# Prompt attention and stream attention merged into one stage of 18 turns

## The edit

Both attentions go through one loop. In turn t the prompt item t is scored; in odd turns a stream is scored and the stream before it is multiplied with its values, in even turns a stream's probabilities are transposed. The prompt keeps one pair of score banks (0 and 1) instead of two, the streams get banks 2 and 3, and bank 6 holds a stream's transposed probabilities and then its output, which DVE copies or adds out of PSUM after each stream (`stream_out`). The output products are placed by tables: one half tile of the linear attention in each of turns 1 to 10, four halves of the attention in turns 13 to 16. Exponentials are kept in two places per map instead of three. Cached keys have three places and values two; the first keys are loaded before the last projection ends, the next keys and values between and behind the tiles of x. One activation with Exp is put into the projections and one into turn 10. The norm of the attention output is taken in steps (tiles 0 and 1, then 2, then 3, then the streams) instead of once for the four prompt tiles. The loads of the first experts' weights stand in another order (1, 0, 2) behind other waits. The computed values stay the same.

```diff
-U_WO = (38, 39, 34, 35)
-G_AT = (0, 2, 3, 4, 5, 6, 7, 8, 9, 10, 11, 13, 15, 17, 18)
+U_WO = (37, 38, 34, 35)
+U_EXP = 36
+G_T = {0: 0, 2: 1, 4: 2, 6: 3, 8: 4}
+G_OUT = {1: (0, 0), 2: (0, 1), 3: (1, 0), 4: (1, 1), 5: (2, 0), 6: (2, 1), 7: (3, 0), 8: (3, 1), 9: (4, 0), 10: (4, 1)}
+A_T = {12: 0, 14: 1}
+A_OUT = {13: (0, 0), 14: (0, 1), 15: (1, 0), 16: (1, 1)}
+TURNS = 18
...
-        NER = 3
+        NER = 2
         E = [[at(f"E{k}{m}", 5 * KW + (2 * k + m) * 512, 512) for m in range(2)] for k in range(NER)]
-        PT = [at(f"PT{k}", 8 * KW + k * 640, 640) for k in range(2)]
...
-        woin = [[win[0], at("woin1", 18 * KW, HW)], [at("woin2", 23 * KW, HW), at("woin3", 33 * KW, HW)]]
+        PT = [at(f"PT{k}", 7 * KW + k * 512, 512) for k in range(2)]
...
+        NK, NV = 3, 2
+        Kc = [at(f"Kc{k}", M0 + k * 2 * KW, 2048)[:, :].rearrange("p (h t) -> p h t", h=H) for k in range(NK)]
+        Vc = [at(f"Vc{k}", M0 + (NK + k) * 2 * KW, 2048)[:, :].rearrange("p (j n) -> p j n", j=4) for k in range(NV)]
...
+            sp.wait_ge(go_done, NT)
+            sp.wait_ge(ss_ready, 1)
+            sp.wait_ge(st_states, 2 * 16)
+            keys(0)
             sp.wait_ge(proj_done, NT * 6)
             for i in range(NT):
                 sp.dma_start(X[:, i, :], x[i]).then_inc(ld_x[i], 16)
-            sp.wait_ge(go_done, NT)
-            sp.wait_ge(ss_ready, 1)
...
-            sp.wait_ge(qbd_ready, 1)
+                if i == 0:
+                    values(0)
+                    keys(1)
+            keys(2)
+            values(1)
             wo_half(1, 1)
...
+            for t in range(1, TURNS - 2, 2):
+                b = (t - 1) // 2
+                if b + NK < NB:
+                    sp.wait_ge(d_s_done, b + 1)
+                    keys(b + NK)
+                if b >= 1 and b - 1 + NV < NB:
+                    sp.wait_ge(d_pv_done, b)
+                    values(b - 1 + NV)
+                if t == 7:
+                    sp.wait_ge(mT_done, NT)
+                    wo_half(1, 0)
...
             sp.wait_ge(d_s_done, NB)
+            sp.wait_ge(s_done, NI)
+            gate_up_of(1)
+            down_of(1)
             sp.wait_ge(vs_ready, 1)
             sp.wait_ge(o_done, NI)
             sp.wait_ge(st_v, NT * 16)
-            sp.wait_ge(woL_ready, 4)
             gate_up_of(0)
             down_of(0)
-            sp.wait_ge(d_pv_done, NB - 1)
-            gate_up_of(1)
-            down_of(1)
             sp.wait_ge(d_pv_done, NB)
             gate_up_of(2)
             down_of(2)
...
                                            scale=1.0 / DV).then_inc(ostd, 1)
+                        if u == U_EXP:
+                            act.activation(pre_exp[:, :], epsc[:, :], ACT.Exp)
...
-                    act.activation(E[m % NER][mm][:, 0:L], bank[2 * (m % 2) + mm][:, 0:L], ACT.Exp,
+                    act.activation(E[m % NER][mm][:, 0:L], bank[mm][:, 0:L], ACT.Exp,
...
-            def turn(m):
-                for i in range(NT):
-                    if m == (G_AT[3 * i] + 1 if i else 0):
-                        g_high(i)
-                if m < NI:
-                    exps(m)
-                if 2 <= m < NI + 2:
-                    pts(m - 2)
-                if m >= 4 and (m - 4) % H == H - 1:
-                    osq((m - 4) // H)
...
-            turn(NI + 1)
-            d_exps(0)
-            turn(NI + 2)
-            wo_high(1, 0)
-            d_exps(1)
-            d_pts(0)
-            d_exps(2)
-            d_exps(3)
-            d_pts(1)
-            osq(NP - 1)
-            act.wait_ge(o_sq, NP)
-            act.activation(ro[:, 0:NP, 0:H], sso[:, 0:NP, 0:H], ACT.Sqrt, bias=epsc[:, 0:1],
-                           scale=1.0 / DV).then_inc(ostd, 1)
-            for b in range(4, NB + 2):
-                if b in (6, 9):
-                    a_high((b - 6) // 3)
-                if b < NB:
-                    d_exps(b)
-                d_pts(b - 2)
-                if b == 4:
-                    wo_high(1, 1)
+            def turn(t):
+                if 2 <= t:
+                    pts(t - 2)
+                if t < NI:
+                    exps(t)
+                if t % 2 and t < NI:
+                    d_exps((t - 1) // 2)
+                if t % 2 == 0 and 2 <= t <= NI:
+                    d_pts((t - 2) // 2)
+                if t in G_T:
+                    g_high(G_T[t])
+                if t in A_T:
+                    a_high(A_T[t])
+                if t >= 6 and (t - 6) % H == 0:
+                    osq((t - 6) // H)
+                if t == 10:
+                    o_std(0, 2)
+                    act.activation(pre_exp[:, :], epsc[:, :], ACT.Exp)
+                if t in (11, 12):
+                    wo_high(1, t - 11)
+            for t in range(NI):
+                turn(t)
...
+            turn(NI)
+            o_std(2, 3)
             h2_out(0)
             std_out(0)
+            turn(NI + 1)
+            a_high(2)
+            osq(NP - 1)
+            o_std(3, 4)
             stream_squares()
-            a_high(2)
+            o_std(4, 5)
...
-            def turn(m):
-                if 1 <= m <= NI:
-                    combine(m - 1)
-                for t in range(1, NS):
-                    if m == G_AT[t] + 1:
-                        g_step(t)
-                if 2 <= m < NI:
-                    maxes(m)
-                if m == 6:
-                    queries()
-                if m >= 3 and (m - 3) % H == H - 1:
-                    ao_out((m - 3) // H)
-            maxes(0)
-            g_step(0)
-            maxes(1)
-            for m in range(1, NI + 2):
-                turn(m)
...
+            def stream_out(b):
+                dve.wait_ge(d_pv_done, b + 1)
+                o = z(C_Q, NP, b // 2 * P, (b // 2 + 1) * P)
+                if b % 2:
+                    dve.wait_ge(sv_ready, b)
+                    dve.tensor_tensor(o, o, bank[6][:, 0:P], ALU.add).then_inc(sv_ready, 1)
+                else:
+                    dve.tensor_copy(o, bank[6][:, 0:P]).then_inc(sv_ready, 1)
...
-            d_max(0)
-            turn(NI + 2)
-            d_max(1)
-            d_comb(0)
-            g_step(NS - 1)
-            d_max(2)
-            d_comb(1)
-            wo_low(1, 0)
-            d_max(3)
-            d_comb(2)
-            dve.wait_ge(ostd, 2)
-            dve.reciprocal(ro[:, 0:NP, 0:H], ro[:, 0:NP, 0:H]).then_inc(ro_ready, 1)
-            dve.wait_ge(x2_ready, 2 * NT)
-            for b in range(4, NB + 3):
-                if b < NB:
-                    d_max(b)
-                if b == 5:
-                    wo_low(1, 1)
-                if 6 <= b:
-                    a_step(b - 6)
-                if b <= NB:
-                    d_comb(b - 1)
-                if b == NB + 1:
-                    sumsq(0)
-            a_step(5)
...
+            def turn(t):
+                if 1 <= t <= NI:
+                    combine(t - 1)
+                if t % 2 == 0 and 2 <= t <= NI:
+                    d_comb((t - 2) // 2)
+                if t < NI:
+                    maxes(t)
+                if t == 0:
+                    queries()
+                if t % 2 and t < NI:
+                    d_max((t - 1) // 2)
+                if t in G_OUT:
+                    g_add(*G_OUT[t])
+                if t in G_T:
+                    g_low(G_T[t])
+                if t in A_OUT:
+                    a_add(*A_OUT[t])
+                if t in A_T:
+                    a_low(A_T[t])
+                if t >= 5 and (t - 5) % H == 0:
+                    ao_out((t - 5) // H)
+                if t % 2 and t >= 3:
+                    stream_out((t - 3) // 2)
+                if t == 10:
+                    o_rcp(0, 2, 2)
+                if t in (11, 12):
+                    wo_low(1, t - 11)
+            for t in range(NI + 1):
+                turn(t)
+            o_rcp(2, 3, 3)
+            sumsq(0)
+            turn(NI + 1)
...
-                    if h == 0:
-                        pe.wait_ge(kT_ready, i + 1)
-                        pe.wait_ge(qT_ready, i + 1)
-                    pe.wait_ge(e_ready, 2 * (m - 1))
+                if h == 0:
+                    pe.wait_ge(kT_ready, i + 1)
+                    pe.wait_ge(qT_ready, i + 1)
+                if m == 0:
+                    pe.wait_ge(z_free, 5 * NT + 2)
+                else:
+                    pe.wait_ge(e_ready, 2 * m)
                 for mm in range(2):
                     rows = slice(64 * mm, 64 * mm + 64)
-                    o = bank[2 * (m % 2) + mm]
+                    o = bank[mm]
...
-                    ins = pe.matmul(bank[5 + i % 2][:, h * P:(h + 1) * P], PT[m % 2][:, j * P:(j + 1) * P],
+                    ins = pe.matmul(bank[5][:, h * P:(h + 1) * P], PT[m % 2][:, j * P:(j + 1) * P],
...
-            def turn(m):
-                if 2 <= m < NI:
-                    att_scores(m)
-                if m == 2:
-                    g_step(1)
```

(169 more changed lines are left out.)

221 lines of the change are left out of this document (84 added, 137 removed).

## The program it belongs to

```python
h = rms_norm(x, norm1_gain)
aq, ak, av, gq, gk, gv, ga, gr = split(h @ w_in)
ao = diff_attend(aq, ak, av, lam, mask)     # 4 heads, two softmax maps each: p0 - lam * p1
    # prompt: 512 keys under a block mask; streams: 512 cached keys and values + 16 new ones
ao = rms_norm(ao, a_out_gain) * (1 - lam_init)
go = rms_norm(gated_linear_attention(...), g_out_gain) * silu(gr)
x = x + concat(ao, go) @ w_out
h2 = rms_norm(x, norm2_gain)
group = argmax(h2 @ w_group + b_group); two best of its 8 experts
x = x + sum of the two experts' SwiGLU, weighted     # 32 experts in all
```

## Baseline

| what | us |
| --- | --- |
| time, median of 3 runs (lowest to highest) | 668.78 (667.98 to 670.2) |
| span of the profiled execution | 668.4 |
| PE busy (share of the span) | 601.0 (90%) |
| DVE busy | 251.0 (38%) |
| ACT busy | 191.9 (29%) |
| POOL busy | 88.7 (13%) |

### Its profile

One profiled execution on the slowest core, in us unless ns is written; L12 is line 12 of the kernel. 1 busy time (PEld: TensorE's weight loads), 2 busy tenths in 40 slices (PEclk: granted clock), 3 DMA queues, 4 the chain that ended last, 5 costly groups with the idle time before them and its releaser, 6 DMA issues.

```text
span 668.4 us, 9410 instructions
## 1 busy us (share of the span) xinstructions
PE 601.0 (90%) x3859; PEld 419.1 (63%) x3859; DVE 251.0 (38%) x536; ACT 191.9 (29%) x439; POOL 88.7 (13%) x125
## 2 busy tenths in 40 slices
PE   4999999999989899978999889999999999999920
PEld 4868787777878676665788773444555555555500
DVE  4733355737548356645334951111111111111106
ACT  4340724322334624547443310111111111111110
POOL 5000000011574200001000120121111111110010
PEclk9999999999999889999899899999999999999975
DMA  8120131111226490038599659999999999999448
GB/s 303 49 94 23 61 141 49 43 64 64 94 91 232 150 425 24 1 137 344 219 414 398 232 172 359 419 424 425 428 422 425 423 427 425 426 423 423 176 159 357
DMA packets 24348, 166.52 MB, mean 249 GB/s; under 512 B 4752, under 2 KB 5328, under 8 KB 11120
## 3 DMA queue, kind: packets, MB, share of 16 engines
q1 hardware_dynamic: 17264, 146.36, 54.4%
q0 software_dynamic: 6320, 16.92, 6.5%
q10 hardware_dynamic: 720, 2.62, 1.0%
HBM read 154.74 MB, written 17.43 MB: 258 GB/s over the span
## 4 chain that ended last, share of the span: by engine, by line
PE 70%; DMA 11%; DVE 7%; ACT 5%; issue 3%; POOL 2%; SPq 2%; POOLq 0%; ACTq 0%; DVEq 0%
PE twin L2236 14%; PE twin L1734 7%; PE twin L1736 7%; PE twin L1735 7%; PE twin L2256 7%; DMA edn<-in_w_dn 6%; PE twin L2207 5%; PE twin L1993 3%; PE twin L1994 3%; PE twin L1995 3%; DMA yg<-ye_dram 2%; PE twin L2225 2%; DMA X<-in_x 1%; PE twin L2074 1%; DVE xsT L1669 1%
## 5 line engine op out<-in xcount | busy, mean ns | idle before, releaser
L2236 PE MATMUL twin<-egu,xsT 128*64 128x512 f32 x512 | 113.4, 595 | 7.1 <-DVE xsT L1669 5.2
L1734 PE MATMUL twin<-wH,hH 128*128 128x512 f32 x240 | 97.4, 406 | 0.0
L1736 PE MATMUL twin<-wH,hL 128*128 128x512 f32 x240 | 94.0, 392 | 0.0
L1735 PE MATMUL twin<-wL,hH 128*128 128x512 f32 x240 | 93.9, 391 | 0.0
L2236 PEld LDWEIGHTS twin<-egu,xsT 128*64 128x64 f32 x512 | 40.6, 137 | 68.8 <-issue 68.2
L1675 DVE TENSOR_TENSOR hs<-sil,twin 128x256 f32<-128x256 f32 x16 | 6.7, 421 | 161.1 <-ACT sil L1062 161.1
L2256 PE MATMUL twin<-edn,hTs 128*64 128x512 f32 x256 | 58.1, 593 | 1.8 <-ACT hTs L1066 1.1
L2207 PE MATMUL twin<-ident 128*128 128x128 f32 x484 | 58.2, 281 | 0.0
L2207 PEld LDWEIGHTS twin<-ident 128*128 128x128 f32 x484 | 56.9, 197 | 0.0
L1062 ACT ACTIVATE sil<-twin 128x256 f32<-128x256 f32 x16 | 6.1, 384 | 163.3 <-PE twin L2236 163.3
L1734 PEld LDWEIGHTS twin<-wH,hH 128*128 128x128 f32 x240 | 45.4, 189 | 10.7 <-issue 1.8
(11 more groups left out here) (318 smaller groups left out, 841.4 us busy)
## 6 DMA issues: line engine op xcount, KB each, us to landing
egu<-in_w_gu SPq DMA_DIRECT2D x32, 2048.0 KB, 35.2
edn<-in_w_dn SPq DMA_DIRECT2D x32, 1024.0 KB, 38.7
win<-in_w_main SPq DMA_DIRECT2D x12, 1024.0 KB, 5.1
Kc<-in_cache_kt SPq DMA_DIRECT2D x8, 1024.0 KB, 8.1
Vc<-in_cache_v SPq DMA_DIRECT2D x8, 1024.0 KB, 7.8
X<-in_x SPq DMA_DIRECT2D x10, 512.0 KB, 8.1
yg<-ye_dram SPq DMA_DIRECT2D x5, 1024.0 KB, 8.9
woin<-in_w_out SPq DMA_DIRECT2D x3, 1024.0 KB, 5.1
```

Of the source, the lines that this page charges most:

```text
L1734: pe.matmul(bank[i][:, :], hH[:, d, i, :], wH[k][:, cs], start=(d == 0), stop=False)
L1735: pe.matmul(bank[i][:, :], hH[:, d, i, :], wL[k][:, cs], start=False, stop=False)
L1736: ins = pe.matmul(bank[i][:, :], hL[:, d, i, :], wH[k][:, cs], start=False, stop=(d == DC - 1))
L2236: ins = pe.matmul(bank[2 + q][CAP * j:CAP * j + CAP, :], xsT[q][:, c, j * CAP:(j + 1) * CAP], egu[places[j]][:, c, :], start=(c == 0), sto ...
```

## Timing with the edit

The kernel now needs 1.6% more time.

The changed kernel takes 679.75 us (median of 4 runs, 677.26 to 681.86); the kernel before, run beside it, 669.49 us (667.98 to 670.81). The ratio is 1.0163, 95% interval 1.0131 to 1.0196: slower, where 660.3 us was forecast. The profiled execution has a span of 677.7 us against 668.4. PE is busy 601.7 us, DVE 251.3, ACT 192.9, POOL 89.7: the work is the same within a microsecond or two on every engine. The experts' first gate product starts at 409.15 us, before at 400.04, so 9.1 of the 9.3 us arise ahead of the experts and nothing comes back behind them.

The account below looks back on a forecast made before the run. Bound by the matrix engine with gaps: of 13.9 us idle about 9 go, the clock gives back 1, the tail takes 1 to 2, net about 8.5 us, so 660.3 us, range 653.5 to 667.0.

Parts of the forecast that it names:

- PE bounds the stage, with 13.9 us idle: From about 228 to 350 us the matrix engine is busy 108.2 of 122 us; the change takes no work from it.
- a turn which holds an output product covers the chain: In the 18 turns, 6.0 us of PE work each covers at most 2.6 us plus scores; about 5 us idle stay.
- The chain itself: Within a turn, the next scores wait for this item's maximum and two exponentials, at most 2.6 us, plus the scores themselves.
- DVE's eight extra copies of the streams' outputs are off the path: In the merged turns, DVE's eight extra copies were claimed to be off the path; no size was given.
- turns 11 and 12, without an output product, cost 3 us of waits: Turns 11 and 12 hold no output product and also split output weights; 3 us of waits expected there.
- the start keeps its wait of 2 us and most of its clock loss: At the stage's start, PE still waits for the first scores, 2 us or so, and keeps most clock loss.
- the tail loses 1 us: At the tail, where the norm now comes in steps, 1 us is lost; the sum allows 1 to 2.
- a gain should reach the end: Behind the stage, the experts' DMA stream at 424 GB/s moves forward with their start, so the net 8.5 us reaches the end.
- The way to the other side that was named: Single score pair and late values add 0.8 us to each of 18 turns, 14.4 us: about 675 us; chance of slower 0.13.

## Review

### Why the prediction was wrong

The forecast was 660.3 us (653.5 to 667.0); the changed kernel took 679.75 us, 1.6% above the kernel before.

The main cause: inside the new turns the matrix engine (PE) runs its short dependent operations back to back, each right behind the one that feeds it, and the output product of 3 us that could cover them stands on the wrong side of the waits. This was shown by moving three operations in PE's program (the prompt's product with the values, the product that transposes a stream's probabilities with DVE's selector matrix, and the transposes of the rows that the output product reads) behind the output product, with every other engine's program untouched: 665.2 us, 14.5 us less, and 0.9942 (0.9911 to 0.9974) of the kernel before. PE's named waits in the stage, 13.7 us in the kernel before and 20.9 in the changed one, fell to 9.9. Moved one at a time, the transposes gave nothing, the stream's product 4.3 us and the values product 4.1 us, and in each case another wait grew.

Point by point:

- That PE bounds the stage, with 13.9 us idle, and that the change takes no work from it, held: PE was busy 601.0 us in all before and 601.7 after.
- That a turn which holds an output product covers the chain, so that about 5 of 13.9 us idle stay, is the step that failed. It set a turn's work, 6.0 us, against a turn's chain, 2.6 us, as though any work of a turn could run in any of its gaps. Each engine runs its list in order, so only work that is listed between producer and consumer covers a dependency. PE's idle time in the stage rose to 21.1 us. Three waits made 19.8 us of waiting: the values product for ACT's copy of the probabilities (7.8 us), the stream's product for DVE's selector (7.6), the transposes of the rows that the output product reads, for DVE's addition in the bank that they share with the product just ended (4.4).
- The chain itself was also cut too short. It counted maximum and exponentials, for which the changed kernel's scores never waited, and left out DVE's own list: addition, copy of the stream's output, combination, selector, 2.2 us in one turn, all behind the end of the output product. With the selector built earlier on DVE, and nothing else changed, the kernel took 673.0 us.
- That DVE's eight extra copies of the streams' outputs are off the path does not hold as said: at the end of each odd turn from the third on such a copy or addition (0.28 us) stands in that list, mostly between the output product's addition and the next selector. What it costs was not measured by itself.
- That turns 11 and 12, without an output product, cost 3 us of waits was too low: in them (301.4 to 318.4 us) PE was idle 5.1 us, and the granted clock of 0.82 cost, by estimate, 17 x 0.18 = 3.1 us more. This is not what made the change lose: before, PE was idle 5.6 us between 290 and 322 us, and with the norm of the attention output (a square root on ACT that stands between exponentials) taken out of turn 10, and nothing else changed, the kernel took 679.9 us.
- That the start keeps its wait of 2 us and most of its clock loss was too dark: the 2.4 us wait went, and the clock between 228 and 240 us rose from 0.72 to 1.00. Loading the Exp table during the projections has a part in it: without that the clock there was 0.86, a wait of 1.4 us came back, and the kernel took 681.95 us, 2.2 us more, though that difference is not clear of noise.
- That the tail loses 1 us was about right: behind the stage the wait for DVE's routing grew from 1.6 to 3.0 us.
- That a gain should reach the end was right in its mechanism: what the stage loses or wins moves the experts' start and nearly the whole of the time behind it (first expert product 9.1 us later, span 9.3 us longer).
- The way to the other side that was named, 675 us through the single score pair and late values, came near in time and not in cause: no score product waits for exponentials and nothing in the stage waits for a DMA. With a third place for exponentials the kernel took 679.8 us, the same. The Trainium skill ("Perfetto Trace Analysis", section "Optimization Strategy") says that the same gap, repeating on the engine that should be saturated, can mean that SBUF or PSUM is too short for the next tile; for the buffer that was tried here it did not, and the order did. A second score pair was not tried, since all eight banks are in use; whether the old order would have lost less with it is not known.

The idea behind the change was sound: with the order mended and the norm moved out of turn 10 the kernel took 659.2 us, 0.9847 (0.9799 to 0.9895) of the kernel before, near what was forecast. PE was then idle 7.1 us between 228 and 356 us, where the forecast left about 5.

Left open: why the kernel before ran at clock 0.72 at the start beyond what the table load explains, why PE's busy time falls by some 3 to 7 us in several of the kernels (595.8 us with the values product moved alone, 601.7 in the changed kernel), and how much the single score pair costs in the mended order, where three of the four kernels wait 1.3 to 1.7 us in the scores for exponentials.

### What to carry to other kernels

When two stages are merged to fill gaps, write down for each short operation what is listed between it and its producer on its own engine, and put the long independent work there; the sum of work in a turn says nothing of this. Look also at the engine that feeds it: an addition that waits for the end of the long product holds all that is listed behind it. When one such wait goes another can grow, so try the moves together before one is dropped as useless: 0, 4.3 and 4.1 us alone made 14.5 us together, and taking the norm out of turn 10, worth nothing in the bad order, was worth 6.0 us in the good one.

### What the runs showed of the hardware

While POOL scaled two 128x512 tiles (2.03 us for both), DVE's operation on 128x1 took 1.07 us and the combination of 128x384 took 1.36 us; one item earlier, with POOL idle, the same two took 0.22 and 0.62 us (timeline of the kernel with the three operations moved on PE):

```profile
281.49 0.22 DVE L1374 SCALAR_TENSOR_TENSOR cc<-es,ri,nlam 128x1 f32<-128x1 f32 x1
281.75 0.62 DVE L1376 SCALAR_TENSOR_TENSOR E<-E,cc 128x384 f32<-128x384 f32 x1
```

The Trainium skill ("SBUF — State Buffer", section "Terms") states that the two engines share a pair of ports, which one holds for a whole instruction while the other is blocked; the additions of 0.85 and 0.74 us, somewhat less than one POOL operation each, agree with it. Not every operation of DVE is held up: in the kernel before, DVE's maximum over a stream's scores in PSUM took 0.70 us while POOL scaled tiles, its mean over all eight:

```profile
315.07 4.03 POOL L675 TENSOR_TENSOR zQ<-zQ,ro 128x512 f32<-128x512 f32 x4 [83.25 <-DVE ro L1499]
...
317.07 0.70 DVE L1429 TENSOR_REDUCE nm<-twin 128x1 f32<-128x528 f32 x1
```

So what work on POOL costs DVE depends on what DVE runs beside it, here 1.6 us on two short operations.

A load of ACT's tables took 1.28 us each time, and a square root between exponentials brought two of them (288.37 and 289.98 us in the kernel with the three operations moved).
